# Half sums of tiles 2 and 3 at the head of the output stage, values in 64-column pairs, and a new order of blocks and steps

## The diff under test

1. The output stage begins with rows 8 to 15 of tiles 2 and 3 (in the order in which the banks come free), then rows 8 to 15 of tiles 0 and 1. ScalarE copies the sums of tiles 2 and 3 to `part`, which lies in the space of `xT`; VectorE adds them to the scaled residual, and later adds rows 0 to 7 from the banks. The second pass's input loads wait for that.
2. `woA` is loaded after the last probabilities have been turned; the residual tiles are loaded earlier against the normalisation's constants.
3. The values are multiplied by 64 columns of weights at a time, two matmuls side by side for the two halves of the rows of a bank, where before 128 columns with one half zero were used and all four summed.
4. Pieces of `woB` are loaded at other blocks: five at the first place, three at the end of the first pass. `wv` is loaded ahead of `wg`; a small identity is loaded late.
5. The order of blocks and the tables of steps are new.

```diff
-BLOCKS = ("x0 K0 g0 q0 q1 q3 q2 x1 V x2 g1 q7 K1 x3 q6 g2 x4 q4 q5 g3 x5 a5 g4 a4 a6 x6 g5 a7 a0 x7 g6 a3 a2 g7 a1"
+BLOCKS = ("x0 K0 g0 q0 q2 q3 q1 x1 V q5 x2 q6 g1 x3 q7 g2 K1 q4 x4 a6 g3 x5 a4 a5 g4 x6 g5 a0 a3 x7 g6 a1 a2 a7 g7"
-WOB_AT = {(0, 12): (6, 7, 4), (0, 14): (0,), (0, 16): (1,), (0, 18): (2,), (0, 20): (3,), (0, 22): (5,)}
+WOB_AT = {(0, 12): (6, 7, 4, 0, 1), (0, 27): (2,), (0, 29): (3,), (0, 31): (5,)}
...
+    part = sb("part", [128, 2, D], F32, at=xT_at + 9216)
...
-                parts = [(0, (i + 1) // 2 - i % 2, h) for h in range(2)] + [(1, i // 2 + 1, h) for h in range(2)]
-                parts = parts[2:] if p == 0 and i < 2 else parts
-                for q, (half, t, h) in enumerate(parts):
-                    ins = e.matmul(PS[:, b, 0:256].rearrange("p (a q) -> p a q", a=2),
-                                   lhsT=V[:, t, j, 64 * h:64 * h + 128], rhs=PTs[:, u % RT, 4 * h + half:4 * h + half + 3:2, :],
-                                   start=(q == 0), stop=(q == len(parts) - 1))
+                parts = [(0, (i + 1) // 2 - i % 2), (1, i // 2 + 1)]
+                parts = parts[1:] if p == 0 and i < 2 else parts
+                for q, (half, t) in enumerate(parts):
+                    for h in range(2):
+                        ins = e.matmul(PS[64 * h:64 * h + 64, b, 0:256].rearrange("p (a q) -> p a q", a=2),
+                                       lhsT=V[:, t, j, 128 * h:128 * h + 64],
+                                       rhs=PTs[:, u % RT, 4 * h + half:4 * h + half + 3:2, :],
+                                       start=(q == 0), stop=(q == len(parts) - 1))
...
             e.wait_ge(woB_in.sem, 16 * 8)
+            for b in PL.first_out[p]:
+                bank_wait(b)
+                y_part(p, 2 + b // 4, b % 4, list(range(8, 15)), last=15)
+            e.wait_ge(lr_d.sem, NLD * 8 * (p + 1))
+            for t in (2, 3):
+                for cg in range(4):
+                    y_part(p, t, cg, [15], last=15)
             for t in range(2):
                 for cg in range(4):
                     bank_wait(4 * t + cg)
-                    y_part(p, t, cg, list(range(8, 15)))
-            e.wait_ge(lr_d.sem, NLD * 8 * (p + 1))
-            for t in range(2):
-                for cg in range(4):
-                    y_part(p, t, cg, [15])
+                    y_part(p, t, cg, list(range(8, 16)))
...
+            for t in (2, 3):
+                for cg in range(4):
+                    e.wait_ge(yp_mm.sem, 4 * (2 * p + t - 2) + cg + 1)
+                    yp_a.on(e.copy(out=part[:, t - 2, cg * 512:(cg + 1) * 512], in_=PS[:, (t % 2) * 4 + cg, :]))
...
+                if t in (2, 3):
+                    e.wait_ge(yp_a.sem, 4 * (2 * p + t - 1))
+                    n = yp_d.on(e.scalar_tensor_tensor(out=yy[:, yb, :], in0=yy[:, yb, :], scalar=ALPHA, in1=part[:, t - 2, :],
+                                                       op0=ALU.mult, op1=ALU.add))
...
+            last = PL.un_end[p] - 1
+            e.wait_ge(tr_in[last % RT].sem, 16 * (last // RT + 1))
             for cg in range(4):
...
                 woA_in[cg].on(e.dma_start(out=woA[:, cg, :, :].rearrange("p k n -> p (k n)"), in_=wouta_d[cg]), 16)
             if p == 0:
+                e.wait_ge(ln_in.sem, 32)
                 for i in range(3):
                     wload(1, i)
...
-                e.wait_ge(ln_in.sem, 32)
+                e.wait_ge(yp_d.sem, 2)
                 for k in range(16):
                     xload(1, k)
```

More of the change, by code:

```diff
@@ L47 @@
 HALVES = ["""
[L48 to L52, removed]
-""".split(), """
[L54 to L58, removed]
+- - l - lll l - - - l lllll ll ll - - SB mSlE BSRBNEEml - S RRN BlSNV EBERSNBRNlmEO - llSBllllRmE NR VVOSBN O lm - - E
+l SBVORV - SNBOEl RE SVBllNO - RESm lVBSVBNR lSE lmNlRBENOlORlN - E - SVV - - RlBmlOENO - - lSVVlB OESOlR - BmNESRll
+lVBlNlSBlmRlNE O - ml - - ESVVBlR OR O SNlEl - VVmBNSBREOll lSlBNlmRNERm N l E - VSOORBl - - - - ESVOVBR - l lSNBO
+ENlSVVBRNEm ERO lSBR - llOSlBlml lN - - - l SVEOV - - - BNlRm - EOmN lS RBlE llVOlVSllBl RNmONl - - - - - lE RVVER
+OlmNONm - - - lVVlOllllO mm - - VV mOO -
+""".split(), """
+- - - - - - - - l - - - - - - llll - l - - - l - lll - - l - - - m ml l l - - - l lm - lSBElSB ERS NB RSENBR lSVBEN
+ERSBO l NS BElll SRNBR - VlmVSNlmEl OERO - BN l R lESVBl Om SlB SVOVlRNE - ll l NE lBVSlRmlN OlB ORENmRN Em SVBOV lO R
+VlSEVBlN OOESl - RBRNSVBENRON El SlBV - - SVOEmlBlROl N S EBlR - SBNVVOl mRN ESR BlO E lSRB lNVVmSEONB llll lll m
+OSERRVN B - - lNmER O - EVSONBR l lVSENBR Ol EmSVBV ONl RESVl lBOlSBlNl OR EmSNBV Rl - - EO VS ml - NlO RBl ElmR - l
+lNVVlSBOOl Nlml m lER N - EVVSBO - R Ol NSERB - l VEVNOSRBN - OERN l lVVmlllOO m m VVm OO
 """.split()]
@@ L151, in __init__ @@
         openb = None
+        self.first_out = []
         def take():
@@ L163, in __init__ @@
             gated = set()
-            for st in STEPS[p]:
+            used = dict.fromkeys(range(8), 0)
+            for at, st in enumerate(STEPS[p]):
                 kind = st[0]
+                if kind == "S":
+                    used[3] = used[4] = at
+                elif kind == "V":
+                    used[6 + self.unit[(p, st[1])] % 2] = at
                 if kind == "ko":
@@ L177, in __init__ @@
                 elif kind == "ipb":
+                    used[openb] = at
                     openb = None
@@ L204, in __init__ @@
                         self.bank[(p,) + st + (gi,)] = take()
+                        used[self.bank[(p,) + st + (gi,)]] = at
                         ngm += 1
@@ L211, in __init__ @@
                         self.bank[(p,) + st] = take()
+                        used[self.bank[(p,) + st]] = at
                         ngm += 1
@@ L240, in __init__ @@
             self.un_end.append(nun)
+            self.first_out.append(sorted(range(8), key=lambda b: used[b]))
         self.noa, self.nod = noa, nod
@@ L509, in build @@
     y_mm = Sig(nc, "outproj_group")
+    yp_mm = Sig(nc, "outproj_recurrence_part")
+    yp_a = Sig(nc, "outproj_part_moved")
+    yp_d = Sig(nc, "outproj_part_added")
     yev_d = Sig(nc, "y_moved")
@@ L726, in values, with y_part @@
             else:
-                parts = [(0, (i + 1) // 2 - i % 2, h) for h in range(2)] + [(1, i // 2 + 1, h) for h in range(2)]
-                parts = parts[2:] if p == 0 and i < 2 else parts
-                for q, (half, t, h) in enumerate(parts):
-                    ins = e.matmul(PS[:, b, 0:256].rearrange("p (a q) -> p a q", a=2),
-                                   lhsT=V[:, t, j, 64 * h:64 * h + 128], rhs=PTs[:, u % RT, 4 * h + half:4 * h + half + 3:2, :],
-                                   start=(q == 0), stop=(q == len(parts) - 1))
+                parts = [(0, (i + 1) // 2 - i % 2), (1, i // 2 + 1)]
[6 more added lines that the diff above has]
+                                       start=(q == 0), stop=(q == len(parts) - 1))
             pv_mm.on(ins)
             free[b] = oev_sig(p, n)
-        def y_part(p, t, cg, rows):
+        def y_part(p, t, cg, rows, first=8, last=7):
             b = (t % 2) * 4 + cg
@@ L739, in y_part @@
                 rhs = woA[:, cg, k, :] if k < 8 else woB[:, k - 8, cg * 512:(cg + 1) * 512]
-                ins = e.matmul(PS[:, b, :], lhsT=uT[:, k, t * 128:t * 128 + 128], rhs=rhs, start=(k == 8), stop=(k == 7))
-            if rows[-1] == 7:
+                ins = e.matmul(PS[:, b, :], lhsT=uT[:, k, t * 128:t * 128 + 128], rhs=rhs, start=(k == first),
+                               stop=(k == last))
+            if rows[-1] == 15 == last:
+                yp_mm.on(ins)
+                free[b] = (yp_a, 4 * (2 * p + t - 2) + cg + 1)
+            elif rows[-1] == 7:
                 y_mm.on(ins)
@@ L818, in prog_pe @@
                     bank_wait((t % 2) * 4 + cg)
-                    y_part(p, t, cg, list(range(8, 16)) + list(range(8)))
+                    if t < 4:
+                        y_part(p, t, cg, list(range(8)), first=0)
+                    else:
+                        y_part(p, t, cg, list(range(8, 16)) + list(range(8)))
             if p == 1:
@@ L1278, in prog_dve @@
                     e.wait_ge(tail_d.sem, TAILS[k - 4])
+                if t in (2, 3):
+                    e.wait_ge(yp_a.sem, 4 * (2 * p + t - 1))
+                    n = yp_d.on(e.scalar_tensor_tensor(out=yy[:, yb, :], in0=yy[:, yb, :], scalar=ALPHA, in1=part[:, t - 2, :],
+                                                       op0=ALU.mult, op1=ALU.add))
+                    e.wait_ge(yp_d.sem, n)
                 for cg in range(ncg):
                     e.wait_ge(y_mm.sem, PL.ym[(p, t, cg)])
-                    part = yy[:, yb, cg * 512:(cg + 1) * 512]
-                    n = yev_d.on(e.scalar_tensor_tensor(out=part, in0=part, scalar=ALPHA, in1=PS[:, (t % 2) * 4 + cg, :],
+                    cols = yy[:, yb, cg * 512:(cg + 1) * 512]
```

(19 more changed lines are left out.)

## What the kernel has to compute

```python
z = x @ W_in + b_in                       # 2048 -> 4608: q | k | v | attn gate | lru input | lru gate
q, k, v, g_attn, x_lru, g_lru = split(z)
# A: 16 query heads, 4 key/value heads of 64, chunks of 64 frames, two chunks of history, ALiBi, sinks
s = q . k * 64**-0.5 - slope * dist       # masked to the band
o_attn = softmax_with_sink(s) . v
# B: causal convolution of width 4, block-diagonal gates, linear recurrence
xc = conv(x_lru); r, i = sigmoid(xc @ w_ga + b_ga), sigmoid(xc @ w_gx + b_gx)
h[t] = a[t] * h[t-1] + sqrt(1 - a[t]**2) * i * xc
u = concat(o_attn * silu(g_attn), h * silu(g_lru))          # 2048 wide
y = LayerNorm(alpha * x + u @ w_out)
```

## Where the time went without the edit

| what | value |
|---|---|
| time, median of 3 (range) | 855.62 us (854.67 to 855.76) |
| the profiled execution: its time, and the span of its slowest core | 860.57 us, 859.5 us |
| spans of the 8 cores | 846.0 to 859.5 us |
| TensorE matmul busy | 817.1 us, 95% |
| VectorE, ScalarE busy | 577.4 us, 491.0 us |
| in-projection matmuls (L608) busy | 435.6 us |
| output matmuls (L740) busy | 119.5 us with woB, 117.7 us with woA |
| values (L730) busy | 38.2 us in 248 matmuls |
| turning of the probabilities, issue to landing | 3.0 us at least, median 3.6, longest 21.4 us |
| output stages on the profiled core | 308.4 to 421.7 us, 728.5 to 848.5 us |
| loads of the second pass's inputs (16) | issued 353.4 to 361.8 us, landed after 5.0 to 42.8 us |

### Profiler output for the unedited kernel

How to read it: one execution, slowest core, us unless ns; L and a number is a source line. 1 busy time by engine, 2 the same in 40 slices (tenths; PEclk the granted TensorE clock), 3 DMA queues, 4 the chain that set the end, 5 groups by cost and what they waited for, 6 DMA issues and landing times.

```text
span 859.5 us, 15071 instructions; the slowest of 8 cores (846.0 to 859.5 us)
## 1 busy us (share of the span) xinstructions
PE 817.1 (95%) x4648; PEld 433.9 (50%) x4732; DVE 577.4 (67%) x1292; ACT 491.0 (57%) x1104; POOL 72.8 (8%) x141
## 2 busy tenths in 40 slices
PE   5998997899999999999999999999999998999995
PEld 2446443344444444444566765656556665444442
DVE  2127886788898841574740679897989997067565
ACT  0056897688879821122254379999899886022111
POOL 9010010000000010300020000000000000000000
PEclk9999999899999999999999999999999999999998
DMA  9999489688666489999697236756576666886413
GB/s 132 171 169 183 79 125 103 118 136 126 108 101 113 84 146 215 286 207 255 220 193 135 50 66 102 123 90 121 82 116 100 106 92 106 184 343 244 172 56 118
DMA packets 99206, 121.93 MB, mean 142 GB/s; under 512 B 75116, under 2 KB 77676, under 8 KB 93240
## 3 DMA queue, kind: packets, MB, share of 16 engines
q0 software_dynamic: 19728, 60.33, 45.0%
q1 hardware_dynamic: 79240, 60.38, 27.3%
q10 hardware_dynamic: 160, 0.26, 0.1%
HBM read 145.71 MB, written 18.14 MB: 191 GB/s over the span
## 4 chain that ended last, share of the span: by engine, by line
PE 77%; DMA 12%; issue 3%; DVE 3%; ACT 3%; POOL 2%; DVEq 0%; ACTq 0%; SPq 0%; POOLq 0%
PE p_PS L608 43%; PE p_PS L740 23%; DMA s_wv<-wv 6%; DMA s_PTs<-s_P 4%; PE p_PS L621 3%; PE p_PS L730 3%; DMA s_woA<-wouta 3%; PE p_PS L696 2%; PE p_PS L663 1%; POOL s_xT L1320 1%; PE p_PS L752 1%; POOL s_w L1323 1%; POOL s_wb L1327 0%; ACT s_Pe L940 0%; ACT s_gA L884 0%
## 5 line engine op out<-in xcount | busy, mean ns | idle before, releaser
L608 PE MATMUL p_PS<-s_xT,s_wb 128*128 128x512 bf16 (+2 forms) x2382 | 435.6, 337 | 5.0 <-issue 2.3
L608 PEld LDWEIGHTS p_PS<-s_xT,s_wb 128*128 128x128 bf16 x2432 | 234.7, 98 | 180.5 <-issue 8.2
L975 ACT ACTIVATE s_junk<-s_yy,s_lnst 128x2048 bf16<-128x2048 f32 (+1 forms) x17 | 33.2, 1952 | 198.9 <-DVE s_lnst L1304 198.9
L940 ACT ACTIVATE s_Pe<-s_ssc,s_negm 128x193 bf16<-128x193 f32 (+3 forms) x272 | 118.7, 445 | 16.9 <-DVE s_negm L1132 10.3
L740 PE MATMUL p_PS<-s_woB,s_uT 128*128 128x512 bf16 x504 | 119.5, 383 | 2.8 <-ACT s_gA L884 2.4
L740 PE MATMUL p_PS<-s_woA,s_uT 128*128 128x512 bf16 x499 | 117.7, 379 | 2.3 <-DMA s_woA<-wouta 1.6
L1282 DVE SCALAR_TENSOR_TENSOR s_yy<-s_yy,p_PS 128x512 f32<-128x512 f32 x66 | 43.2, 684 | 93.7 <-DMA s_yy<-xp 55.9
L740 PEld LDWEIGHTS p_PS<-s_woB,s_uT 128*128 128x128 bf16 x512 | 50.4, 99 | 63.3 <-issue 4.6
L740 PEld LDWEIGHTS p_PS<-s_woA,s_uT 128*128 128x128 bf16 x512 | 50.0, 98 | 62.2 <-issue 2.1
L1316 POOL DMA_DIRECT2D s_wb<-win x59 | 31.3, 531 | 562.0 <-PE p_PS L608 522.9
L1128 DVE TENSOR_TENSOR s_ssc<-p_PS,s_bias 128x384 f32<-128x384 f32 (+3 forms) x136 | 66.8, 533 | 8.7 <-PE p_PS L696 7.8
(11 more groups left out here) (151 smaller groups left out, 802.4 us busy)
## 6 DMA issues: line engine op xcount, KB each, us to landing
s_wb<-win POOLq DMA_DIRECT2D x59, 512.0 KB, 6.0
s_yy<-xp SPq DMA_DIRECT2D x16, 1024.0 KB, 11.1
yp<-s_yy SPq DMA_DIRECT2D x15, 1024.0 KB, 5.8
s_woA<-wouta POOLq DMA_DIRECT2D x8, 1024.0 KB, 12.8
s_xT<-xt POOLq DMA_DIRECT2D x16, 272.0 KB, 26.9
s_xT<-xt POOLq DMA_DIRECT2D x16, 256.0 KB, 19.9
s_woB<-woutb POOLq DMA_DIRECT2D x8, 512.0 KB, 12.7
s_wv<-wv POOLq DMA_DIRECT2D x2, 1024.0 KB, 31.3
```

The lines of the kernel that those rows point to most:

```text
L608: ins = e.matmul(PS[:, b, 0:hi - lo], lhsT=wpart(p, i, k), rhs=xT[:, k, lo:hi], start=(k == 0), stop=(k == 15))
L940: ins = e.activation(out=Pe[:, u % 2, w, 0:nk + 1], in_=ssc[:, u % 2, w, ko_:ko_ + nk + 1], func=AF.Exp, bias=negm[:, u % 2, w:w + 1], acc ...
```

## On the chip

Slower: a run takes 2.0% more time than it did.

The changed kernel took 871.6 us (median of 4 runs, 869.91 to 872.5) against 855.14 us (852.86 to 855.76) for the kernel before in the same session: a ratio of 1.0195, 95% interval 1.0169 to 1.0221. It is 2% slower. All times here are medians of the executions in the chip's faster state; five executions of three of the experiments' kernels fell into its slower one (890 to 957 us) and are left out.

What follows compares the result with a forecast made beforehand. The prediction took TensorE, busy 95% of the span, to set the time nearly everywhere. It summed 5 us of waits plus 6 us from 130 to 200 us, minus 1 us for pairs, to 10 us less: 846.5 us, range 838 to 857.

Steps and rivals of the forecast that it cites:

- The two additions of 2.3 us each would fit in VectorE's gaps: Output stage: VectorE's two additions, about 2.3 us each like its other 2048-wide operations, fit in its gaps; no cost counted.
- 14 us of work that needs neither woA nor the last units, and wv loaded ahead of wg, would take away 5 of 6 us of idle time: Start and ends of passes: work done ahead and the earlier wv remove about 5 of 6 us of TensorE's waits.
- The three waits: TensorE's waits: 2.4 us for the last gate's bank, 1.6 us for woA at pass ends, 2.1 us for wv at the start.
- The new table of blocks and steps would be neutral elsewhere: Order of blocks and steps: taken as neutral outside the stretches counted, so no term in the sum.
- The values in 64-column pairs would gain nothing and lose 1 us: Attention values on TensorE: pairs gain nothing; 62 units at 0.02 us more lose 1 us.
- Half of the 13 us idle or lost by the clock from 130 to 200 us would come back: From 130 to 200 us: 10 us idle and 3 us lost by clock; moving w_out pieces returns half, 6 us.
- The way to slower: Second pass's inputs, waiting for the second addition, come 5 us late and turns cost another 3 us: 863 us; slower's chance 0.14.
- turns held up by five pieces of w_out: In the slower case, five w_out pieces loaded together hold up the turned probabilities longer than before, by another 3 us.

## Looking back

### Why the prediction was wrong

It said 846.5 us, 838 to 857; the kernel took 871.6. The main cause of the loss is in the output stages, where two things go together. First, their new head (rows 8 to 15 of tiles 2 and 3 multiplied ahead) gives VectorE a backlog that TensorE meets at one bank wait in the second pass: 7.7 us, and 1.1 to 1.7 us more at the low clock behind it, on every core. With the recurrence's states, whose turning needs that bank, turned two tiles later the kernel took 862.4 us instead of 871.6, and the head alone, put on the kernel before, took 870.7 us. Second, the new order of blocks and steps ends the recurrence 8.6 us after the first output stage's start instead of 1.8 us before it, which delays woA and every transfer behind it. Holding woA back so, on the kernel before with the head alone, raised the time from 870.7 to 880.0 us; that the delay does the same in the changed kernel is argued from this and from the trace, where the last residual tile lands 117.6 us into the stage instead of 108.7. The changed kernel with its head taken out took 871.2 us: there TensorE waits for the late woA itself, 4.2 to 8.4 us in each output stage, so the head loses time and hides a loss at once.

By stages, as medians over the cores, the change gained 4.8 us up to the first output matmul and 5.5 us in the second pass, and lost 10.5 us from the first output matmul to the 64th in-projection matmul of the second pass and 13.3 us in the second output stage.

- **The two additions of 2.3 us each would fit in VectorE's gaps.** This is the step that failed most. The gaps were an average over the stage. Before, VectorE had 14 us per tile; now TensorE finishes tiles 0 and 1 12 to 15 us later in the stage and tiles 2 and 3 follow at 6.9 us each, where VectorE needs 10.5. The work was the same size and its spacing was not. The Trainium skill, TensorEngine Tiling (Array Packing), PSUM Bottleneck, says of tiling that it speeds up TensorE but not the emptying of PSUM, which may then become the bottleneck. Here no tiling made the output matmuls faster; the work done ahead brought two tiles closer together, and 10.5 against 6.9 us is the same imbalance by another way.
- **14 us of work that needs neither woA nor the last units, and wv loaded ahead of wg, would take away 5 of 6 us of idle time.** The three waits did go, but 1.4 or 1.5 us of wait for the last recurrence row came at the start of each output stage. Of the 4.8 us gained up to the first output matmul the values in pairs are 4.0. And the end of the first output stage was no longer TensorE's to set. In the kernel before, the changed one and eight variants the second pass's 64th in-projection matmul comes 120 to 126 us after the issue of woA's second piece (medians over the cores; single cores 116 to 132), with the head or without, while the recurrence's end moved over 10 us in the stage. In the kernel before, the 122.5 us from the first output matmul to that point are nearly all TensorE's own work, about as long as this chain; so I read it that earlier work on TensorE had next to nothing to shorten.
- **The new table of blocks and steps would be neutral elsewhere.** Neutral in the two passes, perhaps: together they became 10.3 us shorter, of which the values in pairs are 4.0 and 3.6 us, 7.6 in sum. Not neutral in where the recurrence ends. I had summed the work and not followed the one product on which the loads depend; the diff shows it, since g7 became the last block.
- **The values in 64-column pairs would gain nothing and lose 1 us.** Wrong by 8 us; they gain 7.3: the change with the values multiplied by 128 columns as before took 878.9 us. I took the price from the sample units, 0.23 us for two. Matmul by matmul, the two of a pair start 3 or 4 ns apart; it is the next pair that starts late, 227 ns on in a sample unit, whose second pair has 32 rows of weights and not 128, and 106 to 130 ns on in a prompt unit, where the shape stays. So a prompt unit takes 0.34 us alone and 0.56 for two in a row, against 0.44 and 0.87. The Trainium skill, TensorEngine Tiling (Array Packing), Key Properties, states that tiles work in parallel and that changing the tiling mode drains TensorE; the 3 ns, and the 227 against 106 ns, agree. The row was real and was of another mix of shapes.
- **Half of the 13 us idle or lost by the clock from 130 to 200 us would come back.** That stretch was read on core 4, the slowest of the profiled execution, which was busy 60.1 of 70 us. Core 0 of the same execution, from 128 to 200 us:

```profile
128.00:200.00 72.00, 69.26 (x364) 31.71 (x364) 60.82 (x143) 62.26 (x149) 6.53 (x12) 0.98 0.84 133
```

  Six others were busy 69.2 to 70.9 of 72 us as well, and the longest turn on these seven took 10.5 to 12.1 us, not 21.4. There were 1 to 3 us to be had; after the change the stretch is full (71.2 to 72.0 us busy). The term was an accident of one core.
- **The way to slower**, priced at 863 us, named the second pass's inputs, issued late behind the second addition, and priced them at 5 us. Its place was right and its delay too small: on core 1 they were issued 69.3 us into the output stage, where the working had 58.6 (367 less the stage's start at 308.4), and TensorE waited 8.9 us for them there. But letting half of them go ahead gave hardly anything back (861.2 us against 862.4, with the states turned later in both), because tile 7's residual is as late. Its other half, turns held up by five pieces of w_out, did not occur: the longest turn on a core is 8.3 to 11.3 us after the change. The backlog of VectorE and the late recurrence were not in it.

What stays open: which transfer in the 120 to 126 us (woA, residuals, constants, stores, inputs) sets their length; the DMA engines' share is 0.99 to 1.06 from 320 to 400 us in the kernel before, so it looks like plain volume, but that was only read and not tested. With the states turned later, the second output stage is still 3.7 us longer than before. Of it, 1.4 us are the wait for the last recurrence row, and bank waits are 1.7 to 5.0 us, where the kernel with the head alone has 0.5. VectorE waits 0.9 to 4.4 us for the normalisation's constants there and 0.0 us with the head alone, which points to the late transfers again; neither was tried alone.

### What to carry to other kernels

Work moved ahead on the busiest engine changes the spacing of what it hands on: set the consumer's time per tile against the new spacing, and look for every place where the producer asks for a buffer back early, above all rare ones in the middle of a loop. Find out what ends a stage besides its busiest engine; where a chain of transfers runs as long, the event that starts that chain (here the last use of the memory under a weight) matters more than the engine's idle time, and a reordering must be followed to that event. Take the price of a stretch from several cores, and the price of an instruction from start to start with the same neighbours.

### What the runs showed that I had not expected

Two matmuls on the two 64-column halves start 3 ns apart and cost 106 to 130 ns per pair at 128 rows by 256 columns moved, but the step to a pair with 32 rows of weights costs 227 ns, and that from the last pair to an ordinary matmul 205 ns. Attention units taken two in a row are therefore cheaper than single ones, 0.28 us each against 0.34.

The wait for the bank in which the recurrence's states are turned was 7.7 us on each of eight cores, in the change, with the head alone on the kernel before, and with woA loaded without waiting for the last turn of the probabilities. The transfers of these three differ and the wait does not, so I put it down to VectorE's own sequence.
